# Gate tile first in each head's filler work, and the mixer's even tiles split later in the last head

## The diff under test

Each head's 80 slices become its own z tile (16 slices) and then the other four tiles of the next head (64 slices). Ahead of the first head only two units are still worked off, not z's two. The SiLU of z and the product with it move into the start of the next head. In the last head the 80 slices are z and then eight units of the even half of the output projection, not ten; the even tiles of the operand are split there in two lots of four behind z, and TensorE waits for them tile by tile in the first unit. Eight units instead of six are left behind the last head. Inside the head, the transposes of k (`by_token(0)`) move from level 3 of the triangular inverse to level 1, and the attention scores of block 2 from level 1 to level 2.

```diff
 # ScalarE
             kv_square(1)
             split(8, 0)
+            kv_norm(1)
             evacuate(0, 3, first=True)
-            kv_norm(1)
-            split(8, 1)
-            evacuate(0, 4, first=True)
-            split(9, 0)
...
-            def halves(g):
-
-                for t in OUT_TILES[g]:
+            def halves(g, tiles):
+
+                for t in OUT_TILES[g][tiles]:
                     nc.scalar.activation(act_hi[:, t, :], mixed[:, t, :], ACT.Copy).then_inc(mx_hi.sem, 1)
+
+            def gate_silu(h):
+
+                act.wait_ge(tile_taken.sem, 4 + 5 * h + 5)
+                nc.scalar.activation(at(mixedf, HEADS + h), at(mixedf, HEADS + h), ACT.Silu).then_inc(z_silu.sem, 1)
...
                 def s(j):
-                    split(HEAD0 // 2 + 5 * (h + 1) + (j + 1) // 2, (j + 1) % 2)
-                    if out and j:
-                        take_sum(j - 1)
-
-                def evacuate_next(t):
-                    if not out:
-                        evacuate(h + 1, t)
+                    split(HEAD0 // 2 + 4 + 5 * h + (j + 1) // 2, (j + 1) % 2)
+                    if out and j >= 3:
+                        take_sum(j - 3)
+
+                def evacuate_next(i):
+                    if i == 0:
+                        evacuate(h, 4, first=True)
+                    elif not out:
+                        evacuate(h + 1, i - 1)
 
                 s(0)
-                if out:
-                    act.wait_ge(unit_used.sem, OUT0)
-                    act.wait_ge(*mix_step.after(h - 1))
-                    act.wait_ge(*av_taken.after(h - 1))
-                    halves(0)
                 if not first:
+                    gate_silu(h - 1)
                     act.wait_ge(*mix_step.after(h - 1, 1))
...
                 nc.scalar.activation(sqa, at(mixedf, h), ACT.Square).then_inc(sq_done.sem, 1)
-                nc.scalar.activation(at(mixedf, HEADS + h), at(mixedf, HEADS + h), ACT.Silu).then_inc(silu_done.sem, 1)
...
                 nc.scalar.preload_act_table_set(LOG_EXP)
+                if out:
+                    act.wait_ge(unit_used.sem, OUT0 - 1)
+                    act.wait_ge(*av_taken.after(h - 1))
+                    halves(0, slice(0, 4))
...
                     nc.scalar.activation(to, to, ACT.Exp, scale=-0.5).then_inc(rstd_made.sem, 1)
+                if out:
+                    act.wait_ge(unit_used.sem, OUT0)
+                    act.wait_ge(*mix_step.after(h - 1))
+                    halves(0, slice(4, 8))
                 act.wait_ge(*gap_masked.after(h))
...
                 weigh(1)
+                by_token(0)
                 s(4)
...
                 weigh(3)
-                by_token(0)
                 level(4)
...
-            take_sum(9)
+            gate_silu(HEADS - 1)
+            take_sum(7)
...
-            halves(1)
-            for m in range(10, KT):
+            halves(1, slice(0, 8))
+            for m in range(8, KT):
 # VectorE
+            def gated_output(h):
+
+                dve.wait_ge(*z_silu.after(h))
+                dve.wait_ge(*mix_step.after(h, 1))
+                V.tensor_tensor(at(mixedf, HEADS + h), act3[:, 1, :], at(mixedf, HEADS + h), ALU.mult).then_inc(mix_step.sem, 1)
...
                     if part == 0:
                         s(0)
-                if out:
-                    low_halves(0)
+                        if not first:
+                            gated_output(h - 1)
 
                 s(1)
                 if not first:
                     ada_columns(h - 1)
+                if out:
+                    low_halves(0, slice(0, 4))
...
                     .then_inc(norm_made.sem, 1)
+                if out:
+                    low_halves(0, slice(4, 8))
...
                                        ALU.mult, ALU.mult).then_inc(mix_step.sem, 1)
-                dve.wait_ge(*mix_step.after(h, 1))
-                V.tensor_tensor(at(mixedf, HEADS + h), act3[:, 1, :], at(mixedf, HEADS + h), ALU.mult).then_inc(mix_step.sem, 1)
...
 # TensorE
                     t = OUT_TILES[g][k]
+                    if g == 0 and 2 * q + slot == OUT0:
+                        pe.wait_ge(*mx_lo.after(0, k + 1))
...
             early(15)
-            kv_squares(1)
-            early(16)
             kv_rotation(1)
-            early(17)
...
                 def run(a, b):
 
-
+                    stream(h, 4 * 2 * UK + a, 4 * 2 * UK + min(b, 2 * UK))
+                    a, b = max(a, 2 * UK) - 2 * UK, b - 2 * UK
                     if not out:
                         stream(h + 1, a, b)
                         return
-                    if a < UK:
-                        return
-                    if a == UK:
-                        pe.wait_ge(*mx_lo.after(0, 8))
-                        a = 0
...
                     if n == 1:
+                        by_token(0)
+                    elif n == 2:
                         scores(2)
-                    elif n == 2:
                         turn(0)
                         scores(3)
                     elif n < 6:
                         turn(n - 2)
-                        if n < 5:
-                            by_token(n - 3)
+                        if n == 4:
+                            by_token(1)
...
-            for m in range(10, KT):
+            for m in range(8, KT):
                 pe.wait_ge(sums_taken.sem, m - 1)
```

More of the change, by code:

```diff
@@ L335, in build @@
         mix_step = signal("mix_step", 2)
-        silu_done = signal("silu_done", 4)
+        silu_done, z_silu = signal("silu_done", 3), signal("z_silu")
         sq_done = signal("sq_done", 3)
@@ L361, in build @@
         av_sum = signal("av_sum")
-        lt_masked = signal("lt_masked")
-        lt_turned = signal("lt_turned")
+        lt_step = signal("lt_step", 2)
         xt_made = signal("xt_made", LEVELS - 1)
@@ L707, in s @@
                 def s(j):
-                    split(HEAD0 // 2 + 5 * (h + 1) + (j + 1) // 2, (j + 1) % 2)
-                    if out and j:
-                        take_sum(j - 1)
-                def evacuate_next(t):
-                    if not out:
-                        evacuate(h + 1, t)
-                s(0)
-                if out:
-                    act.wait_ge(unit_used.sem, OUT0)
-                    act.wait_ge(*mix_step.after(h - 1))
-                    act.wait_ge(*av_taken.after(h - 1))
-                    halves(0)
+                    split(HEAD0 // 2 + 4 + 5 * h + (j + 1) // 2, (j + 1) % 2)
[6 more added lines that the diff above has]
+                        evacuate(h + 1, i - 1)
+                s(0)
                 if not first:
+                    gate_silu(h - 1)
                     act.wait_ge(*mix_step.after(h - 1, 1))
-                act.wait_ge(tile_taken.sem, 4 + 5 * h + 5)
+                else:
+                    act.wait_ge(*kv_step.after(1, 1))
+                act.wait_ge(tile_taken.sem, 4 + 5 * h + 4)
                 nc.scalar.activation(sqa, at(mixedf, h), ACT.Square).then_inc(sq_done.sem, 1)
-                nc.scalar.activation(at(mixedf, HEADS + h), at(mixedf, HEADS + h), ACT.Silu).then_inc(silu_done.sem, 1)
                 for part in (0, 1, 2):
@@ L730, in head @@
                     if part < 2:
-                        act.wait_ge(*silu_done.after(h, part + 2))
+                        act.wait_ge(*silu_done.after(h, part + 1))
                         nc.scalar.activation(tmp[:, part, :], act3[:, part, :], ACT.Square).then_inc(sq_done.sem, 1)
@@ L831, in _ @@
             head(HEADS - 1, out=True)
-            take_sum(9)
+            gate_silu(HEADS - 1)
+            take_sum(7)
             act.wait_ge(*av_taken.after(HEADS - 1))
             act.wait_ge(*mix_step.after(HEADS - 1))
-            halves(1)
-            for m in range(10, KT):
+            halves(1, slice(0, 8))
+            for m in range(8, KT):
                 split((OUT0 + m + 1) // 2, (m + 1) % 2)
-                for t in range(3 * (m - 10), min(3 * (m - 9), KT)):
+                for t in range(2 * (m - 8), 2 * (m - 7)):
                     act.wait_ge(*x2_sum.after(0, t + 1))
@@ L1105, in _ @@
             kv_scaled(1)
-            low(8, 1)
             kv_rotated(1)
-            low(9, 0)
             dve.wait_ge(*pads_made.after(0))
@@ L1111, in _, with low_halves @@
             dve.wait_ge(*gate_v.after(0))
-            def low_halves(g):
-                for t in OUT_TILES[g]:
+            def low_halves(g, tiles):
+                for t in OUT_TILES[g][tiles]:
                     dve.wait_ge(*mx_hi.after(0, 8 * g + 1 + OUT_TILES[g].index(t)))
@@ L1117, in low_halves @@
                         .then_inc(mx_lo.sem, 1)
+            def gated_output(h):
+                dve.wait_ge(*z_silu.after(h))
+                dve.wait_ge(*mix_step.after(h, 1))
+                V.tensor_tensor(at(mixedf, HEADS + h), act3[:, 1, :], at(mixedf, HEADS + h), ALU.mult).then_inc(mix_step.sem, 1)
             def head(h, first=False, out=False):
```

(49 more changed lines are left out.)

## What the kernel has to compute

```python
proj = hn @ w_in[l]
aq, ak, av, dqkv, dz, db, da = jnp.split(proj, split_points, axis=-1)
attn_out = axial_gqa_attention(aq, ak, av, attn_q_norm[l], attn_k_norm[l])   # 8 query heads, 2 kv heads
dn_out = bidir_gated_deltanet(dqkv, dz, db, da, dn_conv_w[l], ...)           # chunked delta rule, both ways;
                                                                            # rms_norm(o) * norm_w * silu(dz)
mixed = jnp.concatenate([attn_out, dn_out], axis=-1) @ w_out[l]
h = h + gt1[:, None, :] * mixed
# then a gated MLP with a depthwise convolution, and a final RMSNorm; all in float32
```

## Where the time went without the edit

| | us |
|---|---|
| time, median of 3 runs (2613.31 to 2613.84) | 2613.78 |
| the profiled execution | 2611.63 |
| its span | 2610.0 |
| TensorE matmuls busy | 2517.7 (96%) |
| VectorE busy | 1477.6 (57%) |
| ScalarE busy | 903.4 (35%) |
| chain that ended last, TensorE's share | 89% |

### One profiled run, no edit

How to read it: one execution, slowest core, us unless ns; L and a number is a source line. 1 busy time by engine, 2 the same in 40 slices (tenths; PEclk the granted TensorE clock), 3 DMA queues, 4 the chain that set the end, 5 groups by cost and what they waited for, 6 DMA issues and landing times.

```text
span 2610.0 us, 34653 instructions
## 1 busy us (share of the span) xinstructions
PE 2517.7 (96%) x11920; PEld 2060.3 (79%) x11920; DVE 1477.6 (57%) x1917; ACT 903.4 (35%) x1274; POOL 201.7 (8%) x278
## 2 busy tenths in 40 slices
PE   4999999999999899989999999999999999999997
PEld 4777787787787678868888888888888888888786
DVE  6837678678678584474444444444444444444454
ACT  4334424424424334342222222222222222222344
POOL 3401121111121021000000000000000000000000
PEclk7999999999999899999999999999999999999998
DMA  9933454454454355323333333323333333333233
GB/s 353 324 109 113 131 161 128 133 158 130 135 157 129 109 145 153 97 73 98 96 96 88 104 97 96 96 88 98 104 96 97 96 89 96 100 96 96 87 95 130
DMA packets 431728, 318.20 MB, mean 122 GB/s; under 512 B 12950, under 2 KB 403905, under 8 KB 431169
## 3 DMA queue, kind: packets, MB, share of 16 engines
q1 hardware_dynamic: 401712, 212.19, 28.2%
q0 software_dynamic: 29184, 104.87, 12.4%
q10 hardware_dynamic: 785, 0.51, 0.1%
HBM read 313.33 MB, written 4.19 MB: 122 GB/s over the span
## 4 chain that ended last, share of the span: by engine, by line
PE 89%; DVE 6%; issue 2%; ACT 1%; DMA 1%; POOL 0%; DVEq 0%; ACTq 0%; POOLq 0%
PE pw L1474 23%; PE pw L1476 22%; PE pw L1475 22%; PE pw L1458 2%; PE pw L1460 2%; PE pw L1459 2%; PE pd L1791 2%; PE pd L1768 1%; PE pd L1783 1%; DMA ka<-in_w_ada_dram 1%; DVE w_lo L969 1%; PE pd L1731 1%; PE pd L1808 1%; PE pd L1803 1%; DVE ada_acc L985 1%
## 5 line engine op out<-in xcount | busy, mean ns | idle before, releaser
L1474 PE MATMUL pw<-act_hi,w_hi 128*128 128x512 f32 x1984 | 793.8, 400 | 3.8 <-DVE w_lo L969 3.0
L969 DVE TENSOR_TENSOR w_lo<-raw,w_hi 128x1024 fp32r<-128x1024 f32 x426 | 524.0, 1230 | 481.4 <-ACT w_hi L573 475.0
L1476 PE MATMUL pw<-act_hi,w_lo 128*128 128x512 f32 x1984 | 774.3, 390 | 0.0
L1475 PE MATMUL pw<-act_lo,w_hi 128*128 128x512 f32 x1984 | 773.1, 390 | 0.0
L573 ACT ACTIVATE w_hi<-raw 128x1024 fp32r<-128x1024 f32 x426 | 450.2, 1057 | 542.9 <-PE pw L1476 444.6
L1474 PEld LDWEIGHTS pw<-act_hi,w_hi 128*128 128x128 f32 x1984 | 373.2, 188 | 90.2 <-issue 16.4
L1475 PEld LDWEIGHTS pw<-act_lo,w_hi 128*128 128x128 f32 x1984 | 373.2, 188 | 81.4 <-issue 6.9
L1476 PEld LDWEIGHTS pw<-act_hi,w_lo 128*128 128x128 f32 x1984 | 372.8, 188 | 78.8
L1474 PE MATMUL pw<-mh_hi,w_hi 128*128 128x512 f32 x704 | 276.1, 392 | 3.0 <-DVE w_lo L969 3.0
L1476 PE MATMUL pw<-mh_hi,w_lo 128*128 128x512 f32 x704 | 274.2, 389 | 0.0
L1475 PE MATMUL pw<-mh_lo,w_hi 128*128 128x512 f32 x704 | 274.0, 389 | 0.0
(11 more groups left out here) (291 smaller groups left out, 2469.8 us busy)
## 6 DMA issues: line engine op xcount, KB each, us to landing
raw<-in_w_up_dram SPq DMA_DIRECT2D x172, 512.0 KB, 4.0
ada_w<-in_w_ada_dram POOLq DMA_DIRECT2D x128, 512.0 KB, 4.6
raw<-in_w_in_dram SPq DMA_DIRECT2D x84, 512.0 KB, 3.9
raw<-in_w_down_dram SPq DMA_DIRECT2D x64, 384.0 KB, 3.4
raw<-in_w_down_dram SPq DMA_DIRECT2D x64, 320.0 KB, 3.2
raw<-in_w_out_dram SPq DMA_DIRECT2D x32, 512.0 KB, 4.6
DD<-in_w_ada_dram POOLq DMA_DIRECT2D x9, 512.0 KB, 8.0
EG<-in_w_ada_dram POOLq DMA_DIRECT2D x9, 512.0 KB, 6.7
```

Source lines behind the costliest of these rows:

```text
L969: V.tensor_tensor(w_lo[slot][:], raw[slot][:], w_hi[slot][:].bitcast(F32), ALU.subtract).then_inc(lo_made.sem, 1)
L1474: M(bank, w_hi[slot][:, k, :], hi[:, k0 + k, :], start=first, stop=False)
L1475: M(bank, w_hi[slot][:, k, :], lo[:, k0 + k, :], start=False, stop=False)
L1476: ins = M(bank, w_lo[slot][:, k, :], hi[:, k0 + k, :], start=False, stop=last)
```

## A guess before measuring

TensorE was taken to set the time where the change acts. Seven heads +37.5 us, last head -5, behind it +1.2 gave +34, rounded to +31: 2645 us, 8 times in 10 within 2624 to 2655.

## On the chip

Slower: a run takes 1.8% more time than it did.

The changed kernel takes 2659.8 us (median of 4 runs, 2658.07 to 2662.68) against 2613.81 us for the kernel before beside it: ratio 1.0179, 95% interval 1.0166 to 1.0191, so 46 us slower. The profiled execution took 2658.07 us, with a span of 2656.0 us against 2610.0.

A forecast was written before the change was run, and what follows sets the result against it.

The forecast's parts named there:

- The main cause: Middle of a head: the next key tile's first slice waits for the gate tile's evacuation, TensorE standing 4.4 us.
- The wait and the clock behind it: In each of seven heads: TensorE stands 4.4 us, then loses about 1.7 us to reduced clock.
- The caution that the clock might stay up in some heads: Behind the new waits: the clock may not fall in every stall, so +34 us was rounded down to +31.
- the credit for the moved scores: In each of seven heads: the softmax wait goes as scores move one level back, a gain of 0.75 us.
- the rounding: On the whole sum: +34 us rounded down to +31, since the clock may not fall in every stall.
- The last head: Last head: waits of 2.8 and 8.3 us and 3.6 us of half clock go, hand-over costs 9.7; net -5 us.
- Behind the heads: After the last head: one more SiLU with its table load delays the next weights by about 1.2 us.

## Review

### Why the prediction had the cause and missed the size

The forecast was 2645 us, 31 us more than before, with a range of 2624 to 2655 us; the kernel took 2659.8 us, 46 us more.

**The main cause, forecast and shown.** The change puts the gate tile first in a head's projection work, so the next key tile, which uses the same PSUM bank, starts in the middle of the head and waits for ScalarE to evacuate the gate tile, behind eight decay exponentials in its program order. The trace after has that wait in all heads: 30.4 us in seven and 7.8 us in the last. Putting the gate tile into the other bank, with all else of the change kept, took the time from 2659.8 to 2608.45 us; putting such a wait alone into the kernel before, by one number, took it from 2612.94 to 2658.26 us. The Trainium skill ("PSUM — Partial Sum Buffer", section "Engine vs sequencer instructions") calls ScalarE's queue strict FIFO. The trace agrees: with the evacuation moved ahead of the exponentials (2.4 us) in ScalarE's program the wait fell from 4.3 to 2.0 us.

**The wait and the clock behind it: nearly right.** The prediction read a wait of 4.4 us a head from where the slice and the evacuation stood in the trace before; it measured 4.3 us. It charged 1.7 us of half clock; the granted clock in the 5 us behind the wait was 0.50 to 0.72 in the seven heads before the last, and with the 5 us after that 2.1 us were lost. The caution that the clock might stay up in some heads, for which it rounded 3 us off the sum, was wrong for a wait of 4.3 us. It holds for a shorter one: behind the wait of 2.0 us, with the evacuation moved ahead, the clock stayed at 1.00 in two of seven heads.

**The step that failed: the credit for the moved scores.** In the sum for the seven heads, 7 x (4.4 + 1.7 - 0.75) = 37.5 us, the prediction let go TensorE's wait of 0.75 us a head for the softmax exponentials, since the scores of block 2 move one level back in the triangular inverse, and put nothing in its place. The wait did go, but two came. TensorE now waits 0.6 us a head for ScalarE's evacuation of the inverse's product: the transposes that stand there now are shorter than the scores were (0.61 against 1.12 us), and the evacuation follows the same exponentials in ScalarE's program. And VectorE, in its program order, stands 2.43 us for the moved scores, and its last gather of the inverse, further down that order, holds TensorE for up to 0.6 us. With those two moves alone in the kernel before, a head took 0.8 us more in the trace, and by the median of ten runs the whole kernel 3.7 us more (ratio 1.0006 to 1.0025), which is 0.5 us a head. So instead of a gain of 0.75 us there is a loss of 0.5 to 0.8 us a head. Those waits explain a net 0.2 us of it; where the rest comes from stays open.

By its terms a head then costs 4.3 + 2.1 + (0.5 to 0.8) = 6.9 to 7.2 us; in the trace heads 1 to 6 cost 6.94 us, not 5.35. With the first head's 4.6 us the seven heads make 46.3 us instead of 37.5. These 9 us, most of them the credit, are the larger part of the 15 us by which 2645 us fell short; 3 more are the rounding, and 3 lie behind the heads.

**The last head: right.** Forecast -5 us, measured -4.4: the two waits of 8.3 and 2.8 us at its start went, and the hand-over came, with 7.8 us where the forecast had 4.4 + 4.3 us.

**Behind the heads: too small.** Forecast +1.2 us for one SiLU and its table load; measured +4.1. TensorE's wait for the next weights grew by 1.6 us (1.9 to 3.5), with more half clock behind it (granted 0.59 over 6.5 us, before 0.74). And the table was not left as it was found: that SiLU is now the last function before the next normalisation for which ScalarE loaded a table, so its Ln and Exp each load a table again. ScalarE's timeline of that normalisation, before (no load) and after:

```profile
1134.44 0.69 ACT L863 ACTIVATE rstd<-pd,cst_sb 128x512 f32<-128x512 f32 x1 [1.22 <-PE pd L1873]
1135.16 0.63 ACT L865 ACTIVATE rstd<-rstd 128x512 f32<-128x512 f32 x1
```

```profile
1177.53 1.28 ACT L872 ACT_TABLE_LOAD   x1
1179.33 0.69 ACT L872 ACTIVATE rstd<-pd,cst_sb 128x512 f32<-128x512 f32 x1 [0.51 <-PE pd L1888]
1180.04 1.28 ACT L874 ACT_TABLE_LOAD   x1
1181.33 0.63 ACT L874 ACTIVATE rstd<-rstd 128x512 f32<-128x512 f32 x1
```

The first load lies in the wait for TensorE's sum, which ends 0.51 us behind it. The second is on the path: TensorE's wait for the MLP's first operand grew from 3.9 to 5.1 us. The prediction did not look that far. The Trainium skill ("ScalarE: Activation LUTs", section "What ACT_TABLE_LOAD costs") gives 1283 ns for the load and about 1380 ns of drain beside it; the load agrees (1.28 us), the drain does not show here: the Ln ends at 1180.02 us, the load starts at 1180.04, and the Exp runs 0.01 us after it. Those 4 us behind the heads are read from the traces; no run took the table load away.

### What to carry to other kernels

With an odd number of tiles per round on two accumulation banks, one pair of neighbours shares a bank, and their hand-over can cost TensorE the delay of the evacuating engine, here 4.3 us a head; before turning the order of tiles, look where in the evacuating engine's program that pair will fall, or choose the bank by tile, not by parity. When a step is moved to remove a wait, ask which engine's queue will now stand in front of it: a removed wait gains only what the next wait behind it does not take back. A long wait was paid twice here, 4.3 us in time and 2.1 us in the clock behind it.

### What the runs showed of the hardware

A wait of 4.3 us of TensorE between full stretches brought half clock in all seven heads before the last (granted 0.50 to 0.72 over 5 us). A wait of 2.0 us did so in five heads of seven and left 1.00 in two, in one execution of one kernel, so a short wait's price differs from head to head by about 1.7 us (0.66 against 1.00 over 5 us).
